# One-core decoder layer with a grouped MoE: the router picks by ranks, the first picks are split around gate's first half, and the end of the program moves into the branch taken

## The chip, the cores and the metric
The kernel runs on one core of a Trainium2 chip. The metric is the device time of one execution in microseconds (us), here the median over runs; a profile of one execution gives the rows that are quoted. Engines are named as the profile names them: PE (TensorE, with PEld for its weight loads), DVE (VectorE), ACT (ScalarE), POOL (GpSimd) and SP (SyncE, which issues the large transfers).

## The reference
One layer on 256 tokens of width 1024, all in f32: three token mixers (differential attention, HGRN2, cross-attention) with gates and one output projection, then a group-limited top-2 mixture of experts and a final norm. What the change touches is the second part:

```python
scores = jax.nn.sigmoid(jnp.dot(t, w_router, ...))        # 256 x 16
sel = scores + router_bias
grp = sel.reshape(-1, N_GROUPS, EXPERTS_PER_GROUP)        # 4 groups of 4
grp_score = jnp.sum(lax.top_k(grp, TOP_K)[0], axis=-1)    # best two of a group
best = jnp.argmax(grp_score, axis=-1)
...
_, idx = lax.top_k(jnp.where(in_group, sel, -jnp.inf), TOP_K)   # 2 experts of the best group
wts = take_along_axis(scores, idx); wts = wts / sum(wts)
for e in range(16):
    a = silu(t @ w_gate[e]) * (t @ w_up[e])               # 1024 -> 512
    y = y + (a * combine[:, e:e+1]) @ w_down[e]           # 512 -> 1024
...
return rmsnorm(x, g_final)
```

Router logits and norms use `t = rmsnorm(x, g_ffn)`, x being the stream behind the mixers.

## The kernel before
The mixers fill the first 297 us and are not touched. Weights of the experts are 96 MB (16 experts, three matrices of 2 MB each), and every one is loaded once, in halves of 1 MB, into nine slots of 2 MB in SBUF (`slot0` to `slot7`, and `slot8` in two pieces). SP issues the transfers in one fixed order, `load_quad`. In front of each it waits until the products of the experts before have read the half slot that it overwrites (semaphore `half_done`, which PE raises once for each half of each matrix). A number `m` counts matrices: six for each pair of experts, two gates, two ups, two downs. `m` 0 to 7 and half of what follows are loaded while the mixers still run.

Behind the mixers comes a serial stretch. `turn_x2` transposes the new x, `logits` multiplies it with the router's weights. DVE adds the squares of x (which ACT made, `ss_half`) and takes the inverse root by Newton steps on 128x2 numbers (`root`), ACT makes the scores (`scores_ready`), and DVE chooses two experts for each token, with about two dozen small instructions, each of which waits for the one before (`then`). `hot_ready` tells PE that the choice is there. Meanwhile PE runs `fill(FILL)`, products that nobody reads; they keep it busy. Then PE counts ranks (how many tokens before this one chose the same expert, `before` and `ones`), which gives each token a slot of 64 for each expert (`slot_of`, `hot_s`). The largest count goes through `routed` into a register: only if an expert has more than 64 tokens are further rounds run. With these inputs no further round is run.

Experts are worked in eight pairs of two, each with 64 slots. `pick` gathers the tokens of two pairs by 32 products (`xn_hi`, `xn_lo` in two rounded parts) in four chunks of two k blocks; ACT copies each chunk to `picked`. `enter` multiplies gate (kind 0) and up (kind 1), in halves h of four k blocks, `leave` down, and `scatter` brings the two experts' results to banks 4 and 5, which DVE adds to x (`add_scatter`). Between them lie ACT's sigmoid, DVE's products (`sig`), and transposes.

At the end DVE reads the count into a register (`value_load`), compares it and jumps over the code of the further rounds, and so does ACT. Then ACT squares x, DVE takes the root, and both scale x by it into `final`, one 128 rows each. SP stores it in two pieces.

## Time and profile before

| | |
|---|---|
| median of 3 runs | 540.91 us (540.3 to 542.05) |
| profiled execution, own time | 543.67 us |
| profiled execution, span | 541.6 us |
| PE busy | 505.3 us (93% of the span) |
| DVE, ACT, POOL busy | 260.0, 197.2, 114.4 us |
| moved by DMA | 149.25 MB, mean 276 GB/s |
| mean granted clock of PE | 0.973 of full speed |

The span runs from the first to the last thing that the profiler saw; the own time of that execution is 2.1 us longer, and the profiled execution is slower than the median. A granted clock of 1.00 is 2.4 GHz and 0.50 is 1.2 GHz.

### The profile page before, as it was taken

The page shows a single profiled execution, that of the slowest core. Times are in us where ns is not written, and L with a number is a line of the kernel's source. Part 1 is how long each engine was busy: PE and PEld are TensorE (multiplying, and loading weights), DVE is VectorE, ACT ScalarE, POOL GpSimd, SP SyncE. Part 2 cuts the span into 40 slices and gives each one's busy share as a digit, 9 for nine tenths or more (in the row PEclk, how much of TensorE's full clock was granted, in tenths as well). Part 3 has the DMA queues.
Part 4 walks back from the last instruction along what each step waited for, and adds up shares of the span by engine and source line. Part 5 has one row for each costly group of instructions (what it writes and reads, how often), then busy time and mean ns, then how long its engine had stood idle before and what let it go on. Part 6 is the DMA issues. An engine that isn't in the chain of part 4 may idle for free.

```text
span 541.6 us, 7223 instructions
## 1 busy us (share of the span) xinstructions
PE 505.3 (93%) x2882; PEld 342.0 (63%) x2882; DVE 260.0 (48%) x470; ACT 197.2 (36%) x309; POOL 114.4 (21%) x75
## 2 busy tenths in 40 slices
PE   6988999998999999999999898999999999998890
PEld 6976899878987888888887553353335344432240
DVE  2965487688556768744752721221323142122054
ACT  4764543434444577755433520121103010301012
POOL 7642424432332534333431000000000000000000
PEclk9997999999999999999999889999999999999995
DMA  8996444444044455357586939999999999999932
GB/s 293 365 383 228 156 156 156 157 155 156 6 152 156 160 189 188 128 209 255 194 315 268 393 140 364 424 422 421 419 422 419 422 422 420 421 422 422 419 147 81
DMA packets 38142, 149.25 MB, mean 276 GB/s; under 512 B 3516, under 2 KB 5976, under 8 KB 25816
## 3 DMA queue, kind: packets, MB, share of 16 engines
q1 hardware_dynamic: 37960, 148.21, 70.5%
q8 instruction: 25, 0.41, 0.3%
q10 hardware_dynamic: 144, 0.52, 0.3%
q14 instruction: 13, 0.11, 0.1%
HBM read 147.68 MB, written 1.05 MB: 275 GB/s over the span
## 4 chain that ended last, share of the span: by engine, by line
PE 78%; DVE 8%; DMA 6%; ACT 3%; issue 3%; SPq 1%; DVEq 0%; ACTq 0%
PE bank L1169 19%; PE bank L910 10%; PE bank L912 9%; PE bank L911 9%; PE bank L1180 9%; DMA slot<-in_w_exp_up_dram 5%; PE bank L1150 3%; PE bank L902 3%; PE bank L903 2%; PE bank L904 2%; DMA slot<-in_w_in_dram 2%; PE bank L1199 1%; PE bank L940 1%; PE bank L1200 1%; DVE w_lo L416 1%
## 5 line engine op out<-in xcount | busy, mean ns | idle before, releaser
L416 POOL TENSOR_TENSOR w_lo<-slot,w_hi 128x1024 fp32r<-128x1024 f32 x42 | 103.9, 2474 | 170.4 <-ACT w_hi L611 170.4
L611 ACT ACTIVATE w_hi<-slot 128x1024 fp32r<-128x1024 f32 x84 | 88.3, 1058 | 94.5 <-PE bank L912 65.0
L1169 PE MATMUL bank<-slot,picked 128*64 128x512 f32 x448 | 112.2, 593 | 2.8 <-DMA slot<-in_w_exp_gate_dram 2.8
L416 DVE TENSOR_TENSOR w_lo<-slot,w_hi 128x1024 fp32r<-128x1024 f32 x42 | 58.6, 1397 | 32.9 <-ACT w_hi L611 32.2
L1169 PEld LDWEIGHTS bank<-slot,picked 128*64 128x64 f32 x448 | 36.4, 137 | 57.5 <-issue 57.4
L910 PE MATMUL bank<-w_hi,act_hi 128*128 128x512 f32 x176 | 72.6, 413 | 0.0
L912 PE MATMUL bank<-w_hi,act_lo 128*128 128x512 f32 x176 | 69.8, 397 | 0.0
L911 PE MATMUL bank<-w_lo,act_hi 128*128 128x512 f32 x176 | 69.6, 395 | 0.0
L1180 PE MATMUL bank<-slot,a_t 128*64 128x512 f32 x256 | 56.9, 596 | 0.5 <-ACT a_t L794 0.5
L902 PE MATMUL bank<-act_hi,w_hi 128*128 128x256 f32 x152 | 43.6, 287 | 0.2 <-DVE w_lo L416 0.2
L904 PE MATMUL bank<-act_hi,w_lo 128*128 128x256 f32 x152 | 43.0, 283 | 0.0
L903 PE MATMUL bank<-act_lo,w_hi 128*128 128x256 f32 x152 | 43.0, 283 | 0.0
L1648 DVE SCALAR_TENSOR_TENSOR down_lo<-bank,small,down_hi 128x512 fp32r<-128x512 f32 x16 | 12.0, 751 | 61.5 <-ACT down_hi L786 61.5
L1180 PEld LDWEIGHTS bank<-slot,a_t 128*64 128x64 f32 x256 | 17.9, 137 | 34.5 <-issue 33.4
L912 PEld LDWEIGHTS bank<-w_hi,act_lo 128*128 128x128 f32 x176 | 33.6, 191 | 7.5
L910 PEld LDWEIGHTS bank<-w_hi,act_hi 128*128 128x128 f32 x176 | 33.7, 191 | 6.6 <-issue 0.3
L911 PEld LDWEIGHTS bank<-w_lo,act_hi 128*128 128x128 f32 x176 | 33.7, 192 | 6.4
L1169 PE MATMUL bank<-slot_half,picked 128*64 128x512 f32 x64 | 28.3, 593 | 2.5 <-DMA slot<-in_w_exp_up_dram 2.5
L786 ACT ACTIVATE down_hi<-bank,small 128x512 fp32r<-128x512 f32 x16 | 11.0, 687 | 51.5 <-PE bank L1180 51.5
L902 PEld LDWEIGHTS bank<-act_hi,w_hi 128*128 128x128 f32 x152 | 29.1, 191 | 1.0 <-issue 0.8
L1663 DVE TENSOR_TENSOR sig<-bank,sig 128x512 f32<-128x512 f32 x8 | 5.5, 692 | 49.9 <-ACT sig L792 49.9
L903 PEld LDWEIGHTS bank<-act_lo,w_hi 128*128 128x128 f32 x152 | 29.1, 192 | 0.0
(267 smaller groups left out, 753.4 us busy)
## 6 DMA issues: line engine op xcount, KB each, us to landing
slot<-in_w_exp_gate_dram SPq DMA_DIRECT2D x32, 1024.0 KB, 15.2
slot<-in_w_exp_down_dram SPq DMA_DIRECT2D x32, 1024.0 KB, 21.3
slot<-in_w_in_dram SPq DMA_DIRECT2D x13, 2048.0 KB, 8.1
slot<-in_w_exp_up_dram SPq DMA_DIRECT2D x24, 1024.0 KB, 17.3
slot_half<-in_w_exp_up_dram SPq DMA_DIRECT2D x8, 1024.0 KB, 20.0
slot<-in_w_branch_dram SPq DMA_DIRECT2D x3, 2048.0 KB, 7.8
slot<-in_w_mem_kv_dram SPq DMA_DIRECT2D x2, 2048.0 KB, 7.9
slot<-in_w_out_dram SPq DMA_DIRECT2D x2, 2048.0 KB, 7.9
```

What stands on the lines that cost most here:

```text
L416: eng.tensor_tensor(w_lo[g % 4][:, :].rearrange(as_, n=width), src, w_hi[g % 4][:, :].bitcast(F32).rearrange(as_, n=width), ALU.subtract)\
L611: act.activation(w_hi[g % 4][:, :].rearrange(as_, n=width), src, ACT.Copy).then_inc(hi_ready, 1)
L902: pe.matmul(dst, hi[:, k, :], x_hi[:, k, :], start=(k == 0), stop=False)
L903: pe.matmul(dst, hi[:, k, :], x_lo[:, k, :], start=False, stop=False)
L904: last = pe.matmul(dst, lo[:, k, :], x_hi[:, k, :], start=False, stop=(k == KT - 1))
L910: pe.matmul(b[t][:, :], t_hi, hi[:, i, :], start=(k == 0), stop=False)
L911: pe.matmul(b[t][:, :], t_hi, lo[:, i, :], start=False, stop=False)
L912: last = pe.matmul(b[t][:, :], t_lo, hi[:, i, :], start=False, stop=(k == kn - 1))
L1150: last = pe.matmul(dst, part[:, t, k * P:(k + 1) * P], hot_s[:, t, :], start=(t == 0 and part is xn_hi), stop=(t == TT - 1 and part is xn_lo))
L1169: last = pe.matmul(b[e * SLOTS:(e + 1) * SLOTS, :], picked[:, k, s0 + e * SLOTS:s0 + (e + 1) * SLOTS], ws[e][:, j, :], start=(k == 0), sto ...
L1180: last = pe.matmul(bank[2 + c][e * SLOTS:(e + 1) * SLOTS, :], a_t[:, k, e * SLOTS:(e + 1) * SLOTS], ws[e][:, j, c * 512:(c + 1) * 512], st ...
L1648: dve.scalar_tensor_tensor(down_lo[:, cols], bank[2 + c][:, :], w_slot[p % 2], down_hi[:, cols].bitcast(F32), ALU.mult, ALU.subtract)\
```

## The change
- **Router.** Within each group of four experts every expert is compared with each other (`beats`, 128x128 numbers for 8 token-group sets of 4x4), masked to the upper triangle (`above`, a constant that POOL makes). Wins minus losses, compared with a falling row of numbers, say whether it is one of the two best; that is multiplied by whether the group is the best. Before, the best group was masked in, and a maximum was sought, taken out, and sought again.
- **Root.** `root_of_tokens` takes the first guess by one instruction, and each Newton step by two instructions with a scalar per partition and one more. The first half of the sum of squares is scaled ahead of the last x.
- **Picks.** Chunks 0 and 1 of the first picks, then gate's first half, then chunks 2 and 3, then gate's second half. DVE makes all rests of x (`rest_of_x`) ahead of the combine weights. The first pair waits for `routed` at down, no longer at gate, and the rank counts move to bank 3.
- **Loads.** In the first turn the two halves of `m` = 12 (pair 2's first gate) go between and behind the halves of `m` = 9.
- **Fill.** `FILL` goes from 5 to 7.
- **End.** The last scatter's second half uses banks 6 and 7. The count is read in the middle of the pairs. `finish` stands directly behind the comparison, in the branch that is taken when there are no further rounds. It works in halves of 512 columns: ACT squares each half behind its add, and four transfers of 256 KB store the result.

```diff
-FILL = 5
+FILL = 7
...
                     order = [(0, 0), (0, 1), (1, 0), (1, 1)]
                     if first_turn and m0 == 8:
-                        order = [(0, 0), (1, 0), (0, 1), (1, 1)]
+                        order = [(0, 0), (1, 0), (0, 1), (0, 4), (1, 1), (1, 4)]
+                    elif first_turn and m0 == 12:
+                        order = [(0, 1), (1, 1)]
...
-            for t in (1, 0):
-                sp.wait_ge(out_ready[t], 1)
-                sp.dma_start(out[0, t * P:(t + 1) * P, :], final[:, t, :]).then_inc(stored, 16)
-            sp.wait_ge(stored, 16 * TT)
+            for c in range(2):
+                cols = slice(c * HALF, (c + 1) * HALF)
+                for t in (1, 0):
+                    sp.wait_ge(out_ready[t], c + 1)
+                    sp.dma_start(out[0, t * P:(t + 1) * P, cols], final[:, t, cols]).then_inc(stored, 16)
+            sp.wait_ge(stored, 16 * 2 * TT)
...
+            def finish(before):
+
+                for n in range(4):
+                    c, t = n // 2, n % 2
+                    act.wait_ge(scat_read, before + (n + 1))
+                    act.activation(sig[:, :], x[:, t, c * HALF:(c + 1) * HALF], ACT.Square,
+                                   accum_out=ss_half[:, n:n + 1]).then_inc(squares_done, 1)
+                    act.wait_ge(squares_done, n_square[0] + n + 1)
+                act.wait_ge(root_ready, 4)
+                for c in range(2):
+                    cols = slice(c * HALF, (c + 1) * HALF)
+                    act.activation(final[:, 0, cols], final[:, 0, cols], ACT.Copy, scale=y_x[:, 0:1])\
+                        .then_inc(out_ready[0], 1)
...
+            with act.If(many < SLOTS + 1):
+                finish(4 * (PAIRS - 1))
+            with act.Else():
                 with act.Fori(1, ROUNDS) as r:
...
+            def root_of_tokens(v, y, n, ready):
+                w = small[:, 154:156]
+                dve.tensor_scalar(y.bitcast(I32), v.bitcast(I32), -0.5, float(0x5f3759df), ALU.mult, ALU.add)
+                then(dve.tensor_scalar(w, v, -0.5, None, ALU.mult))
+                for i in range(3):
+                    for t in range(TT):
+                        last = dve.scalar_tensor_tensor(n[:, t:t + 1], y[:, t:t + 1], y[:, t:t + 1], w[:, t:t + 1],
+                                                        ALU.mult, ALU.mult)
+                    then(last)
+                    then(dve.scalar_tensor_tensor(y, n, 1.5, y, ALU.add, ALU.mult))
+                dve.engine_nop().then_inc(ready, 1)
...
+            dve.tensor_tensor(beats4, sel_a.unsqueeze(2).to_broadcast(every), sel_a.unsqueeze(3).to_broadcast(every),
+                              ALU.is_gt)
             then(dve.tensor_reduce(grp, duo, AX_X, ALU.max))
+            dve.tensor_tensor(beats4, beats4, above.rearrange("p (i j) -> p i j", j=SIZE).unsqueeze(1)
+                              .to_broadcast(every), ALU.mult)
             top = first_max(grp, GROUPS, other)
+            dve.tensor_reduce(won, beats4, AX_X, ALU.add)
+            then(dve.tensor_reduce(lost, beats4.rearrange("p a i j -> p a j i"), AX_X, ALU.add))
+            then(dve.tensor_tensor(won, won, lost, ALU.subtract))
...
+            then(dve.scalar_tensor_tensor(eq.rearrange("p t (g e) -> p (t g) e", g=GROUPS), won,
+                                          float(N_EXPERTS - 2), lim, ALU.add, ALU.is_lt))
```

How the first loads behind the hole stand on SP, before (names are slot and matrix; `turned_done` and `half_done` are what it waits for):

```order
L517 DMA slot8_half0_57<-in_w_exp_up_dram 128x2048 [waits turned_done]
L517 DMA slot8_half1_58<-in_w_exp_up_dram 128x2048 [waits turned_done]
L517 DMA slot1_50<-in_w_exp_up_dram 128x2048 [waits half_done] x2
L517 DMA slot2_51<-in_w_exp_down_dram 128x2048 [waits half_done]
L517 DMA slot4_53<-in_w_exp_down_dram 128x2048 [waits half_done]
```

And in the changed kernel, from the same place:

```order
L521 DMA slot8_half1_58<-in_w_exp_up_dram 128x2048 [waits turned_done]
L521 DMA slot1_50<-in_w_exp_up_dram 128x2048 [waits half_done]
L521 DMA slot5_54<-in_w_exp_gate_dram 128x2048 [waits half_done]
L521 DMA slot1_50<-in_w_exp_up_dram 128x2048 [waits half_done]
L521 DMA slot5_54<-in_w_exp_gate_dram 128x2048 [waits half_done]
L521 DMA slot2_51<-in_w_exp_down_dram 128x2048 [waits half_done]
```

The two halves of slot5 moved ahead of the first down matrix, one of them ahead of slot1's second half.

The end of DVE's program in the changed kernel, from the last adds to the jump (`final` is the output buffer, `small` holds the sums and roots; rows of the root's turns are left out):

```order
L1695 TENSOR_TENSOR x_59<-x_59,bank6 128x512 [waits scat_done]
L1695 TENSOR_TENSOR x_59<-x_59,bank7 128x512 [waits scat_done]
L1773 COMPARE_AND_BRANCH
L1754 TENSOR_TENSOR final_119<-x_59,gain_87 128x512 [waits scat_read,gfin_loaded]
L1758 TENSOR_SCALAR small_96<-small_96 128x2 [waits squares_done]
L1754 TENSOR_TENSOR final_119<-x_59,gain_87 128x512 [waits dve_step]
L1760 SCALAR_TENSOR_TENSOR small_96<-small_96 128x2 [waits squares_done]
...
L1764 SCALAR_TENSOR_TENSOR final_119<-x_59,small_96,gain_87 128x512 x2
L1773 UNCONDITIONAL_BRANCH
L1776 UNCONDITIONAL_BRANCH
```

Before, the same place had the load of the count and the comparison directly behind the adds, with the code of the further rounds behind them:

```order
L1641 TENSOR_TENSOR x_59<-x_59,bank4 128x512 [waits scat_done]
L1641 TENSOR_TENSOR x_59<-x_59,bank5 128x512 [waits scat_done]
L1698 TENSOR_LOAD ints_101 [waits routed]
L1699 COMPARE_AND_BRANCH
L1700 UNCONDITIONAL_BRANCH
L1702 TENSOR_SCALAR p_da_89<-p_da_89 128x32
```

The final work stands in line behind the comparison now, and the far jump behind the work.

## Rows read from the trace of the kernel before

**Rows 1.** Busy time of each engine in two stretches, with clock, DMA share, GB/s.

```profile
core 0: us, PE busy (x) PEld busy (x) DVE busy (x) ACT busy (x) POOL busy (x), PEclk, DMA share, GB/s
...
311.00:330.00 19.00, 18.93 (x94) 9.80 (x94) 5.03 (x14) 3.95 (x9) 0.00 (x0) 0.90 0.51 182
330.00:495.00 165.00, 163.25 (x802) 68.05 (x798) 41.86 (x73) 27.02 (x51) 0.00 (x0) 1.00 1.01 421
```

**Rows 2.** The page's groups of gate and up products, with idle time before them.

```profile
L1169 PE MATMUL bank<-slot,picked 128*64 128x512 f32 x448 | 112.2, 593 | 2.8 <-DMA slot<-in_w_exp_gate_dram 2.8
...
L1169 PE MATMUL bank<-slot_half,picked 128*64 128x512 f32 x64 | 28.3, 593 | 2.5 <-DMA slot<-in_w_exp_up_dram 2.5
```

**Rows 3.** The chain that ended last, its end: start, length, what.

```profile
484.71 26.02 DMA slot<-in_w_exp_up_dram
...
528.68 2.89 issue
...
534.05 0.18 DVE small L1276
```

**Rows 4.** Stretches with the granted clock (the figure behind POOL).

```profile
308.00:310.00 2.00, 1.91 (x9) 1.91 (x10) 1.57 (x5) 0.00 (x0) 0.00 (x0) 0.51 0.96 406
...
314.00:316.00 2.00, 2.00 (x16) 2.00 (x14) 1.48 (x5) 1.36 (x4) 0.00 (x0) 0.78 0.05 20
...
505.00:510.00 5.00, 3.65 (x16) 1.26 (x16) 0.69 (x1) 0.35 (x1) 0.00 (x0) 1.00 1.01 418
```

**Rows 5.** Instructions in order of time, router and ranks, PE and DVE.

```profile
301.74 4.03 PE L1059 MATMUL bank<-masks,ident 128*128 128x448 f32 x10
...
303.45 0.19 DVE L1570 TENSOR_TENSOR p_da<-p_da 128x24 f32<-128x24 f32 x1
303.55 0.17 DVE L1571 TENSOR_TENSOR p_da<-p_da 128x16 f32<-128x16 f32 x1
...
304.86 0.36 DVE L1579 TENSOR_SCALAR p_da<-p_da 128x4 f32<-128x4 f32 x2
...
307.65 0.38 DVE L1591 SCALAR_TENSOR_TENSOR p_da<-p_da 128x16 f32<-128x16 f32 x2
...
308.09 0.61 PE L1132 MATMUL bank<-p_da,p_da_t 128*128 128x16 f32 x2 [2.33 <-DVE p_da L1591]
...
309.81 0.69 DVE L1619 TENSOR_TENSOR hot_s<-p_da_t,p_da 128x512 fp32r<-128x512 f32 x1
...
310.42 1.24 DVE L1600 SCALAR_TENSOR_TENSOR xn_lo<-x,small,xn_hi 128x256 fp32r<-128x256 f32 x2
```

**Rows 6.** The chain that ended last, the last eight picks before gate.

```profile
316.29 1.18 PE bank L1150 x8
```

**Rows 7.** Instructions in order of time: a pick's copy, gate and up, the issue.

```profile
313.83 0.84 ACT L777 ACTIVATE picked<-bank,small 128x256 f32<-128x256 f32 x2 [6.24 <-PE bank L1150]
...
317.40 13.95 PE L1169 MATMUL bank<-slot,picked 128*64 128x512 f32 x64
...
321.12 3.76 SPq L517 DMA_DIRECT2D slot<-in_w_exp_up_dram x2
```

**Rows 8.** The line of the loads: issue at 327.9, its landing, and landings 352 to 376.

```profile
L517 SPq DMA_DIRECT2D slot<-in_w_exp_down_dram x1: 328/328/328, 327.9 to 327.9; - x1
DMA to landing us min/median/max: 5.5/5.5/5.5
...
DMA to landing us min/median/max: 9.0/14.6/16.9
```

**Rows 9.** Instructions in order of time: half squares, last adds, output issues.

```profile
284.94 0.63 ACT L687 ACTIVATE tmp<-x 128x512 f32<-128x512 f32 x1 [2.32 <-DVE x L1362]
...
285.70 0.63 ACT L687 ACTIVATE tmp<-x 128x512 f32<-128x512 f32 x1
...
527.48 1.28 DVE L1641 TENSOR_TENSOR x<-x,bank 128x512 f32<-128x512 f32 x2 [0.29 <-PE bank L1200]
...
537.21 0.85 SPq L529 DMA_DIRECT2D out_dram<-final  x2
```

**Rows 10.** The window in which the output's transfer ends.

```profile
540.00:541.00 1.00, 0.00 (x0) 0.00 (x0) 0.00 (x0) 0.00 (x0) 0.00 (x0) 0.50 0.64 246
```

More of the change, by code:

```diff
@@ L578, in _ @@
                                     pattern=[[1, P]], channel_multiplier=-1))
+            then(pool.memset(above, 1.0))
+            then(pool.affine_select(out=above.rearrange("p (i j) -> p i j", j=SIZE),
+                                    in_=above.rearrange("p (i j) -> p i j", j=SIZE), compare_op=ALU.is_gt, fill=0.0,
+                                    base=0, pattern=[[-1, SIZE], [1, SIZE]], channel_multiplier=0))
             pool.memset(route, 0.0).then_inc(consts_made, 1)
@@ L1136, in _, with pick @@
             pe.matmul(rk[2], ones, hot[:, 1, :], start=False, stop=True).then_inc(rank_done, 1)
-            def pick(g):
+            def pick(g, chunks=range(4)):
                 pe.wait_ge(hots_ready, g + 1)
-                for c in range(4):
+                for c in chunks:
                     if isinstance(g, int) and g == 0:
@@ L1215, in pair @@
                         if kind == 0:
+                            if p == 0 and h == 1:
+                                pick(g, (2, 3))
                             pe.wait_ge(pick_read, g * 4 + (2 * h + 2))
@@ L1247, in round_ @@
             def round_(r):
-                pick(r * (PAIRS // GROUP))
+                if not isinstance(r, int):
+                    pe.wait_ge(scat_read, r * (4 * PAIRS))
+                pick(r * (PAIRS // GROUP), (0, 1))
                 for p in range(PAIRS):
@@ L1548, in _ @@
             dve.wait_ge(squares_done, 8)
[L1549 to L1550 removed]
+            then(dve.scalar_tensor_tensor(v_x, ss_half[:, 2:4], 1.0 / D, ss_x, ALU.mult, ALU.add))
+            root_of_tokens(v_x, y_x, n_x, root_ready)
             def first_max(src, width, dst):
@@ L1634, in stage_weights, with add_scatter @@
                     .then_inc(hotc_ready, 1)
-            def add_scatter(i, c):
+            def add_scatter(i, c, last=False):
+                first = 6 if last and c == 1 else 4
                 cols = slice(c * 512, (c + 1) * 512)
@@ L1686, in _ @@
             stage_hot(0, 0)
-            rest_of_x(1)
+            for c in range(1, 4):
+                rest_of_x(c)
             then(dve.tensor_tensor(comb, score, hot, ALU.mult))
@@ L1704, in _ @@
                     round_(r)
-                dve.wait_ge(scat_read, 4 * PAIRS * ROUNDS)
-            dve.wait_ge(scat_read, 4 * PAIRS)
-            dve.engine_nop().then_inc(residual_ready, 1)
-            dve.wait_ge(gfin_loaded, 16)
-            for t in range(TT):
-                last = dve.tensor_tensor(final[:, t, :], x[:, t, :], gain[:, :], ALU.mult)
-            then(last)
-            dve.wait_ge(squares_done, 10)
-            root(ss_x, v_x, y_x, n_x, D, root_ready)
-            dve.tensor_scalar(final[:, 1, :], final[:, 1, :], y_x[:, 1:2], None, ALU.mult)\
-                .then_inc(out_ready[1], 1)
+                steps[0] = done
+                finish(4 * (PAIRS * ROUNDS - 1))
 _INS = ["x", "mem", "g_mix", "w_in", "da_lambda", "da_sub_g", "hg_lower_bounds", "hg_out_g", "g_mem",
```

101 lines of the change are left out of this document (59 added, 42 removed).

## The prediction, written before the changed kernel ran

> **What bounds the kernel now.** I read the windows first, then the page's groups, then the chain of waits. From 330 to 495 us the DMA engines have no free time (share 1.01, 421 GB/s); from 311 to 330 they are busy only half of the time (0.51), a hole of 0.49 x 19 = 9.3 us [rows 1]. In those 165 us TensorE is busy too, and nearly as tight: over the whole gate and up work it waits for weights for only 2.8 + 2.5 = 5.3 us [rows 2]. The chain that ended last leaves TensorE for a transfer that was in the queue until 510.73 us (484.71 + 26.02) [rows 3]. So the weight stream sets the end of the last pair, and whatever closes the hole before 330 us moves that end, one for one, until TensorE is the bound. Behind the last pair comes an ending with no transfer in it: 2.89 us in which VectorE waits for nothing visible (528.68 to 531.57), and the root from 534.05 on [rows 3].
>
> **Where the hole comes from.** SyncE can't refill a half slot before the gate products have read it. Gate starts at 317.40 us, SyncE's first issue is at 321.12 [rows 7], and the first for a down matrix at 327.9 [rows 8]. Before gate stand the router on VectorE, whose result lets the rank products start at 308.09 after TensorE has idled 2.33 us, and the first picks [rows 5]. After that idle time the granted clock reads 0.51, the 1.2 GHz level, and it is back only inside the window 314 to 316 (0.78) [rows 4].
>
> **Part 1, root and router.** Dependent small VectorE steps follow each other every 0.20 us (534.05 is the first of twelve that end at 536.43) [rows 3]. Two that don't depend on each other start 0.10 apart (303.45, 303.55), but two with a scalar operand per partition take 0.38 together (307.65) [rows 5]. The new root has one 0.20 step, a pair of 0.30, and three turns of 0.38 + 0.20 = 1.74, so 2.24 us against thirteen steps (one addition and the twelve) of 0.198 = 2.57: it gains 0.3. In the router everything from the group mask (304.86) to 308.05 (307.65 and its pair) goes, 3.2 us [rows 5]. It is replaced by two products over 128 numbers, two reductions over 128, a subtraction, a comparison and the last pair. No row shows 128 numbers; the nearest are 16 numbers (0.17) and 512 (0.69) [rows 5], and in proportion I take 0.3, of which 0.23 is pace when the next doesn't depend on it. That is 0.23 + 0.23 + 0.23 + 0.34 + 0.22 + 0.22 + 0.38 = 1.85, a gain of 1.35 (2.3 with the small price, none with the large one). hot_ready comes at 308.05 - 0.3 - 1.35 = 306.4.
>
> **Part 2, seven keep-warm products.** Ten records (five products) took 4.03 us from 301.74 [rows 5]; fourteen take 4.03 + 4 x 0.376 = 5.5 and end at 307.3. They outlast the router by 0.9 us, which is a loss, but TensorE no longer idles and I expect the clock to stay at 2.4 GHz. From the start of the rank products to hot_s was 1.72 us (308.09 to 309.81); six records at the low clock are in it, which I take to halve (0.21 to 0.12 each, the latter from [rows 6]), so 1.15. hot_s runs 308.4 to 309.1; rank and fill products (ten at 0.117, two at 0.376) end at 309.2.
>
> **Part 3, split picks.** Eight pick records at full clock take 1.18 us with their drain (0.12 apart) [rows 6]. Chunk 0 is done at 310.3. Chunk 1 needs VectorE's second rest, 1.24 us behind hot_s [rows 5], so it starts at 310.3 and is done at 311.4. ScalarE copies each in 0.84 [rows 7]: gate's first half can start at 312.35. It is a quarter of the 64 records that take 13.95 us, 3.43 each quarter at the pace of 0.2145, with 0.15 of drain: done at 315.9, and SyncE issues at 316.1 where it issued at 321.12. The picks for the second half then stand **in front of** gate's second half: sixteen records (1.9), the last drain and copy, in all about 3.0 us, so that half starts at 318.75 where it started at 320.83. TensorE gains 2.1 us here and not 5.
>
> **Part 4, the order of the loads.** SyncE waits in order. Now slot5 (pair 2's gate) comes between the two halves of slot1, so the first half of gate frees 2 MB of transfers, not 1. Second-half issue: 318.75 + 3.43 + 0.15 + 0.14 = 322.5. The transfer issued at 327.95 into an empty queue landed 5.5 us later [rows 8]; it is the third behind the hole, and with it the stream is full. Before, then, the third landed at 327.95 + 5.5 = 333.45. Now the third is slot1's second half, close behind the second, so a little less than 5.5: 322.5 + 5.35 = 327.85. The same number of transfers is left behind it, so the stream ends **5.6 us** earlier. Two bounds on that. TensorE frees slots only 2.1 us earlier, so queues get thinner by 3.5; the thinnest later on was a landing of 9.0 us, against 5.3 for an empty queue [rows 8], which caps the gain at 2.1 + 3.7 = 5.8. And TensorE in the last pair has 5.3 + 2.1 = 7.4 us to give, enough. From below: if the next load (now at 342.1) finds the queue dry, or the router gains nothing, it is 4.5.
>
> **Part 5, the end.** In the old clock: VectorE's adds of 0.64 [rows 9] run from 526.0; with banks 6 and 7 TensorE needn't wait for the first one and the last add ends at 528.5, not 528.7. The reading of the count is done in pair 4, under weight products that keep TensorE busy. If the branch that falls through costs about 0.1, ScalarE squares halves behind each add, 0.76 apart when back to back (284.94, 285.70) [rows 9] and 0.80 with a wait: 526.65 to 529.85, the last two of four held by ScalarE, not by VectorE. VectorE's gain products fit beside. Then v, pair, three turns: root at 532.2. Halves on both engines, 0.64 each as the adds: the first output issue at 532.95 where it was 537.21 [rows 9]. The 1 MB left then was landed at about 540.65 (the DMA share of 540 to 541 is 0.64 [rows 10]), 3.44 later; four issues of 0.43 keep up with 0.62 us of data each, so landed at 536.4. The far jump is now behind the work, beside the output's transfer. Gain **4.2 us**; 3.6 if smaller pieces land 0.6 later.
>
> Page "Runtime: NRT & Kernel Launch", Instruction fetch mechanics, of the Trainium skill says that a taken branch whose target is outside the fetched pages waits for a fetch; the 2.89 us [rows 3] fit that, and a branch that falls through would be spared. Its page "Advanced Engine Details and Errata", Control Flow Timing, puts a compare-and-branch at about 108 ns; by that alone the 2.89 us would not be the branch's, and the end would gain only 1.3. No run here shows which.
>
> **Sum.** 5.6 + 4.2 = 9.8 us. The profiled execution's span is 541.6 and its own time 543.67, 2.8 above the median of 540.91; the sum makes it 531.8 and 533.9, and against the median **531.1**.
>
> **Rivals.** *The gap at the end stays* (a compare-and-branch costs it, taken or not): 2.9 less, 534.0. For it: only a jump that was taken is in the trace. Against: the work now follows in line. 8%. *The stream is paced by TensorE's frees, not by its start*: the chain of waits is TensorE's from 330 to 484 us, and slots come free only 2.1 us earlier; then 2.1 + 4.2 = 6.3, 534.6. Against: the share of 1.01 [rows 1]. 12%. *The fill doesn't hold the clock*, or it falls at the new waits of about 1 us before each half of gate: gate's first half then takes 6.9 us instead of 3.4, 534.6. For: 2.33 us of idle time were enough. Against: in the last pair TensorE idles 1.35 of the 5 us from 505 to 510 and the clock reads 1.00 [rows 4]. 8%. *Slower than before*: the same fall, but lasting. Half a clock costs TensorE half of the time that it lasts. TensorE alone would end at 2.1 + 5.3 + 4.2 = 11.6 us under the old end, so above the old time plus 0.3% (1.6 us) it takes 26 us at 1.2 GHz; the fall of before lasted 6 to 7 [rows 4]. It gives 543 if it lasts 28 us (540.9 - 11.6 + 14 = 543.3). 3%.
>
> **Numbers.** As forecast 66%, its own range 530.0 to 532.6 (4.5 and 3.6 from below, 5.8 and 4.5 and a better router from above). The three rivals in between, 28%, lie at 534.0 to 534.6. The other 3% is for gains both small. A measurement here can tell about 0.3%, 1.6 us. All but the last rivals are faster by more: faster 0.93, same 0.04, slower 0.03. The range, 529.6 to 534.8, leaves out the slow case and some of the tails.
>
> **What would show it.** hot_ready near 306.4 and no idle time of TensorE before the rank products; the granted clock 1.00 from 306 on; gate's first half at 312.4, its second at 318.8; SyncE's issues at 316.1 and 322.5; the DMA share of 311 to 330 near 0.8; the wait for up weights of the last pair ending near 505.1; less than 0.3 us between VectorE's last add and its next work; four squares behind the adds; the first output issue 4.3 us nearer to the last add. I'm wrong if the stream shows new holes behind 330 us, if clock or gap stay, or if the 128-number products cost over 0.5 us each.

## The result, and the profile after

| | before | after |
|---|---|---|
| median of four runs each | 541.48 us; 540.91 without one of 584.27 | 535.18 us (534.07 to 537.23) |
| ratio of the fast runs, 95% interval | | 0.9887 (0.9843 to 0.9931) |
| profiled execution: span, own time | 541.6, 543.67 us | 533.0, 534.82 us |
| mean granted clock | 0.973 | 0.985 |

The execution of 584.27 us is a slow run and is left out of the comparison. The changed kernel is faster by 5.7 us, and by 5.3 and 6.0 in two later series (e1, e15). I had forecast 9.8, so the kernel came out at 535.2 where I wrote 531.1 (529.6 to 534.8). The profiles show nearly every step at its forecast moment; what failed is what I took off from where.

**A common zero.** The mixers end at slightly different moments, so I count from the last mixer's first addition to x for its second half of columns, the **mark**: 297.26 us before, 296.10 after. Its row in the trace of the changed kernel, in order of time (start, length, engine, line, idle time ahead in brackets):

```profile
296.10 1.28 DVE L1410 TENSOR_TENSOR x<-x,bank 128x512 f32<-128x512 f32 x2 [8.51 <-PE bank L939]
```

**The front.** The rows of the changed kernel that answer to [rows 5 to 7], 1.16 us earlier by the clock of the trace:

```profile
303.74 0.29 DVE L1634 TENSOR_REDUCE p_da<-p_da 128x32 f32<-128x128 f32 x1
303.94 0.37 DVE L1635 TENSOR_REDUCE p_da<-p_da 128x32 f32<-128x128 f32 x1
...
304.79 0.38 DVE L1641 SCALAR_TENSOR_TENSOR p_da<-p_da 128x16 f32<-128x16 f32 x2
...
305.94 0.29 PE L1159 MATMUL bank<-p_da,p_da_t 128*128 128x16 f32 x2
...
306.94 0.69 DVE L1672 TENSOR_TENSOR hot_s<-p_da_t,p_da 128x512 fp32r<-128x512 f32 x1
...
311.00 3.65 PE L1196 MATMUL bank<-slot,picked 128*64 128x512 f32 x16 [0.93 <-ACT picked L787]
...
314.72 0.33 SPq L521 DMA_DIRECT2D slot<-in_w_exp_up_dram  x1
...
317.68 4.51 PE L1196 MATMUL bank<-slot,picked 128*64 128x512 f32 x20 [0.93 <-ACT picked L787]
...
321.40 0.33 SPq L521 DMA_DIRECT2D slot<-in_w_exp_up_dram  x1
```

No idle time stands ahead of the ranks (L1159), where [rows 5] had 2.33. In the old clock (plus 1.16) gate's first half starts at 312.16 (forecast 312.35), its second at 318.84 (318.75), SyncE issues at 315.88 and 322.56 (316.1, 322.5). The instructions over 128 numbers took 0.29 and 0.37, where I took 0.3. The third transfer behind the hole, issued at 321.40, landed 4.7 us later, and the windows answer to [rows 1] and [rows 4]:

```profile
DMA to landing us min/median/max: 4.7/4.7/4.7
```

```profile
core 0: us, PE busy (x) PEld busy (x) DVE busy (x) ACT busy (x) POOL busy (x), PEclk, DMA share, GB/s
...
306.00:308.00 2.00, 2.00 (x15) 1.56 (x14) 1.61 (x4) 0.12 (x1) 0.00 (x0) 1.00 1.01 426
308.00:310.00 2.00, 2.00 (x16) 1.72 (x14) 2.00 (x5) 0.84 (x2) 0.00 (x0) 1.00 1.01 426
...
311.00:330.00 19.00, 17.18 (x86) 7.11 (x86) 2.82 (x10) 2.40 (x6) 0.00 (x0) 1.00 0.79 301
330.00:495.00 165.00, 164.10 (x805) 68.06 (x804) 42.27 (x74) 27.32 (x51) 0.00 (x0) 1.00 1.01 419
```

The clock stays at 1.00, the share of the hole rose from 0.51 to 0.79 (forecast near 0.8). Behind it the share is full, but the rate is 419 and not 421 GB/s.

**The end.** The chain that ended last in the changed kernel answers to [rows 3]:

```profile
479.12 26.07 DMA slot<-in_w_exp_up_dram
...
522.39 0.69 DVE x L1695
523.08 0.03 issue
...
523.18 0.69 DVE final L1754
...
526.60 0.17 DVE small L1316
```

The wait for the last up weights ends at 505.19, 506.35 in the old clock: 4.4 us earlier than before and not 5.6. The gap behind the last add shrank from 2.89 to 0.03. ScalarE's halves and SyncE's four issues (answering to [rows 9]), and the windows of the output's transfer (answering to [rows 10]):

```profile
521.31 0.63 ACT L821 ACTIVATE sig<-x 128x512 f32<-128x512 f32 x1 [1.41 <-DVE x L1695]
...
523.58 0.63 ACT L821 ACTIVATE sig<-x 128x512 f32<-128x512 f32 x1
...
527.58 2.08 SPq L535 DMA_DIRECT2D out_dram<-final  x4
```

```profile
528.00:529.00 1.00, 0.00 (x0) 0.00 (x0) 0.21 (x1) 0.24 (x1) 0.00 (x0) 0.50 0.58 211
529.00:530.00 1.00, 0.00 (x0) 0.00 (x0) 0.00 (x0) 0.00 (x0) 0.00 (x0) 0.50 0.96 352
530.00:531.00 1.00, 0.00 (x0) 0.00 (x0) 0.00 (x0) 0.00 (x0) 0.00 (x0) 0.50 1.04 387
531.00:532.00 1.00, 0.00 (x0) 0.00 (x0) 0.00 (x0) 0.00 (x0) 0.00 (x0) 0.50 0.33 111
```

### The profile page after: what moved, and what is told of

Same layout as the page of the kernel before. It is cut to its first block, busy times and chain, and to the rows that moved or that the text cites. A ratio compares the mean times of both kernels' runs of the same rounds, so it can differ in the third digit from the quotient of the medians.

```text
span 533.0 us, 7239 instructions
## 1 busy us (share of the span) xinstructions
PE 502.8 (94%) x2886; PEld 339.6 (64%) x2886; DVE 259.1 (49%) x465; ACT 198.0 (37%) x314; POOL 115.0 (22%) x77
## 4 chain that ended last, share of the span: by engine, by line
PE 79%; DVE 8%; DMA 6%; ACT 3%; issue 2%; SPq 1%; ACTq 0%; DVEq 0%
PE bank L1196 18%; PE bank L937 10%; PE bank L939 10%; PE bank L938 9%; PE bank L1207 9%; DMA slot<-in_w_exp_up_dram 5%; PE bank L1177 3%; PE bank L929 3%; PE bank L930 3%; PE bank L931 3%; DMA slot<-in_w_in_dram 2%; PE bank L1086 1%; PE bank L1227 1%; PE bank L967 1%; PE bank L1228 1%
## 5 line engine op out<-in xcount | busy, mean ns | idle before, releaser
L804 ACT ACTIVATE a_t<-bank 128x512 f32<-128x512 f32 x8 | 4.8, 598 | 65.9 <-PE bank L1254 65.9
```

## The experiments

All times below are medians beside runs of the kernel before on the same chip; the ratio is to those. Three columns come from the one profile of each kernel, in us behind its mark: when gate's two halves start (its first and its 17th product), when the third transfer behind the hole has landed, and **leaves**, the end of the last recorded weight load of a down product (the last such product ends 0.9 us later). The tail from there to the end of the span is 18.0 us with the old ending and 14.3 to 15.0 with the new one (e4 16.4, e9 15.4).

| kernel | gate's halves | third landing | leaves | median us | ratio |
|---|---|---|---|---|---|
| before, first profile | 20.14, 23.62 | 36.19 | 226.27 | | |
| after | 14.90, 21.58 | 30.03 | 222.13 | 535.18 | 0.9887 |
| e1, changed again | 14.91, 21.60 | 30.12 | 221.73 | 536.06 | 0.9897 (0.9868, 0.9926) |
| e2, before + 7 fills | 18.33, 21.82 | 34.24 | 224.44 | 541.14 | 0.9992 (0.9976, 1.0008) |
| e3, down early | 14.91, 21.60 | 30.01 | 221.97 | 535.60 | 0.9883 (0.9855, 0.9910) |
| e4, jump taken | 14.91, 21.60 | 29.98 | 221.74 | 536.32 | 0.9908 (0.9879, 0.9936) |
| e5, before again | 18.59, 22.07 | 33.93 | 224.70 | 542.13, one run | |
| e6, before a third time | 18.46, 21.95 | 33.72 | 224.45 | 540.52, one run | |
| e7, late load | 14.91, 21.60 | 30.24 | 222.07 | 535.68 | 0.9890 (0.9855, 0.9924) |
| e8, new end alone | 18.41, 21.90 | 33.65 | 224.37 | 538.16 | 0.9930 (0.9904, 0.9957) |
| e9, two stores | 14.91, 21.60 | 30.21 | 221.43 | 535.74 | 0.9883 (0.9861, 0.9904) |
| e10, old load order | 14.91, 21.60 | 33.54 | 224.16 | 538.43 | 0.9930 (0.9905, 0.9956) |
| e11, whole picks | 16.25, 19.74 | 32.01 | 221.95 | 535.56 | 0.9878 (0.9851, 0.9905) |
| e12, waits in the fill | 18.40, 25.10 | 34.38 | 226.25 | 540.21 | 0.9976 (0.9958, 0.9993) |
| e13, whole picks + 5 fills | 15.80, 19.29 | 29.93 | 220.03 | 534.43 | 0.9853 (0.9828, 0.9877) |
| e14, new order + new end | 18.41, 21.90 | 32.43 | 222.56 | 536.61 | 0.9912 (0.9886, 0.9938) |
| e15, changed, a third time | 14.91, 21.60 | 30.03 | 221.60 | 535.16 | 0.9878 (0.9843, 0.9912) |
| e16, e13's kernel again | 15.79, 19.27 | 29.60 | 219.95 | **533.03** | 0.9846 (0.9812, 0.9880) |
| e17, changed, 5 fills | 14.45, 21.13 | 29.71 | 220.96 | 536.47 | 0.9902 (0.9868, 0.9935) |

### e1: the changed kernel again

> The changed kernel once more, to size the whole step. The profile pair says: 4.2 us by the weight stream and 3.3 us by the ending, 7.5 in all, with 1.2 us of the 8.6 in the span coming from the mixers, which the change leaves alone. Theory A (the two traces compared are typical): 7 to 8 us faster, ratio 0.986 to 0.987. Rival (the first timing is right and the trace flatters): 6 us, 0.989.

536.06 us, 5.3 below the kernel before on that chip. Gate's halves and the third landing agree with the first profile's to 0.1 us, leaves to 0.4.

### e2: seven fill products alone, on the kernel before

```diff
-FILL = 5
+FILL = 7
```

> The kernel before with seven keep-warm products in the place of five, nothing else. Theory A (the clock fell because TensorE idled 2.3 us, and a shorter idle time of 0.8 us keeps it): granted clock 1.00 through ranks and picks, gate starts 3 to 3.5 us earlier against the last addition to x in front of the router, SyncE's first issue too, and the kernel is about 3 us faster. Rival (the clock falls for another reason, for example because the rank products are small): the clock still reads 0.50 behind the ranks and the time is the same within 0.3%.

541.14 against 541.37 us, ratio 0.9992: no difference. Its profile shows the clock whole, with 0.82 us of idle time ahead of the ranks, and gate's first half 1.8 us earlier than in the first profile of before; yet nothing of that is in the median. Was the front of that first profile not what most executions do? e5 and e6 look at that. Against their profiles e2's gate starts only 0.1 to 0.3 us earlier: its ranks come no earlier, and in the middle of its picks, at the full clock, TensorE waits for VectorE's rests of x.

```profile
311.88 0.39 PE L1150 MATMUL bank<-hot_s,xn_hi 128*128 128x256 f32 x1 [0.81 <-DVE xn_lo L1600]
```

### e5 and e6: the kernel before, two more profiles

> The kernel before, unchanged, for a second profile. Its 17 timed runs lie at 539.9 to 544.2; the one profiled so far took 543.67 and had the lowest mean clock (0.973). Theory B (the fall of the clock behind the router is not in every execution: the 2.3 us of idle time are near the edge, and a typical execution keeps 2.4 GHz): if this execution takes 541 us or less, its clock reads 1.00 in the 6 us behind the ranks and gate starts 18.3 us behind the last addition to x, where it was 20.1; if it takes 543 or more, the clock reads 0.5. Rival A (the clock falls each time and the spread comes from the mixers): 0.5 there whatever the time.

> The same kernel once more, to see how often: theory B expects at least one of the two with the clock at 1.00 behind the router and gate 18.3 us behind the last addition to x; rival A expects 0.5 and 20.1 us in both.

The same 2.33 us of idle time, and the clock falls in both, as the rival had it, but gate starts near the 18.3 us of the theory: the fall comes later and lasts for less of the ranks and picks. Windows of e5, then of e6, clock behind POOL's figure:

```profile
310.00:312.00 2.00, 2.00 (x9) 1.59 (x8) 1.93 (x6) 0.00 (x0) 0.00 (x0) 0.58 0.98 414
312.00:314.00 2.00, 2.00 (x12) 2.00 (x11) 1.93 (x5) 0.84 (x2) 0.00 (x0) 0.57 1.03 434
314.00:316.00 2.00, 1.93 (x17) 1.76 (x15) 1.37 (x5) 1.68 (x4) 0.00 (x0) 1.00 0.07 29
```

```profile
308.00:310.00 2.00, 2.00 (x10) 1.43 (x10) 1.97 (x5) 0.00 (x0) 0.00 (x0) 0.80 0.97 410
310.00:312.00 2.00, 2.00 (x12) 2.00 (x10) 1.86 (x7) 0.84 (x2) 0.00 (x0) 0.50 1.05 442
312.00:314.00 2.00, 2.00 (x15) 1.95 (x15) 1.78 (x6) 1.27 (x4) 0.00 (x0) 0.85 0.28 115
```

In the first profile the ranks themselves ran at 0.51 and the clock came back inside 314 to 316 [rows 4]; gate's first half started 20.14 us behind the mark, here 18.59 and 18.46. The third landing is at 33.93 and 33.72 where it was at 36.19, leaves at 224.70 and 224.45 where it was at 226.27. The saving that I read off that profile was partly this one execution's own lateness.

### e3: is the queue dry behind the third landing?

In the changed kernel the landings behind the third fall back: they come 6.2 us earlier than in the first profile of before up to the 28th transfer, 5.1 at the 30th, 4.7 at the 40th. Here SyncE gets two more transfers ahead of that place.

```diff
+                    elif first_turn and m0 == 14:
+                        order = [(0, 2), (1, 2), (0, 0), (0, 1), (1, 0), (1, 1)]
+                    elif first_turn and m0 == 16:
+                        order = [(0, 1), (1, 1)]
```

> The changed kernel, with one down matrix of pair 2 (both halves; its slot is free since pair 0's down) loaded ahead of pair 2's up matrices in the first turn. In the changed kernel the transfer of pair 2's first up half landed 3.96 us behind the one before it and not 2.49, since SyncE waited for pair 1's gate. Theory A (the stream ran dry there, and that is what took 1.2 us of the forecast gain): no such gap, the last weights land 1.2 us earlier and the kernel is 1.0 to 1.3 us faster than the changed one. Rival (the gap is made up for later, by TensorE's frees): the same within 0.3 us.

535.60 us, as the changed kernel, and the spacing of 3.97 us instead of 2.49 still stands at the 30th transfer, now with 8.8 us of transfers queued ahead of it. An empty queue isn't the reason for that gap.

### e4 and e7: the branch at the end

e4 puts `finish` behind the further rounds again, so that the jump is taken; ScalarE alike.

```diff
-            with dve.If(many < SLOTS + 1):
-                finish(4 * (PAIRS - 1))
-            with dve.Else():
+            with dve.If(many > SLOTS):
                 with dve.Fori(1, ROUNDS) as r:
...
+                finish(4 * (PAIRS * ROUNDS - 1))
+            with dve.Else():
                 steps[0] = done
-                finish(4 * (PAIRS * ROUNDS - 1))
+                finish(4 * (PAIRS - 1))
```

> The changed kernel with the branches the other way round: the further rounds stand in line, and the final work of ScalarE and VectorE stands behind a jump that is taken; the count is still read in the middle. Theory A (the 2.9 us were the jump): VectorE idles 2.8 us between its last addition and the gain product, and the kernel is 2.5 to 2.9 us slower than the changed one. Rival (the 2.9 us were the reading of the count into a register): no gap, the same time.

e7 leaves the branch in line and reads the count behind the last add, as before; ScalarE alike.

```diff
-                if p == PAIRS // 2:
-                    dve.wait_ge(routed, 1)
-                    many = dve.value_load(ints[0:1, 0:1])
                 pair(0, p)
+            dve.wait_ge(routed, 1)
+            many = dve.value_load(ints[0:1, 0:1])
```

> The changed kernel with the reading of the count into a register back at the end, in front of the comparison that falls through. With the jump taken instead, VectorE idled 2.0 us behind its last addition where 0.03 stood. Theory (the 2.9 us of before are 2.0 of jump and 0.9 of the reading): 0.8 to 1.0 us of idle time here, the kernel 0.5 to 1.0 us slower than the changed one. Rival (the reading is hidden under the additions): no gap.

The chain of e4 behind the last add, then that of e7:

```profile
522.09 0.68 DVE x L1695
522.77 1.99 issue
524.77 0.02 DVEq L1751
```

```profile
522.93 0.56 DVE x L1694
523.48 0.03 issue
```

The jump alone brings 1.99 us back. The late read costs nothing by itself: it runs beside the adds. So 2.0 of the 2.89 us [rows 3] belong to the taken jump; the other 0.9 appears in neither, and load and jump together, as before, weren't tried on the new ending. In the profile e4's first output issue is 2.0 us later behind the last add, and the end of the span 1.5 (11.51 against 10.00 in e1). In the medians e4 is only 0.3 us behind e1 where I expected 2.5 to 2.9; an interval of 1.6 us either way leaves 1.5 open, so what the jump costs is shown by the chain and not by the time.

### e8: the new ending alone

The front is taken back to that of before: fill, router, root, picks, VectorE's rests of x and the order. The later wait for `routed` and the bank of the rank counts stay new.

```diff
-FILL = 7
+FILL = 5
...
-                        order = [(0, 0), (1, 0), (0, 1), (0, 4), (1, 1), (1, 4)]
-                    elif first_turn and m0 == 12:
-                        order = [(0, 1), (1, 1)]
+                        order = [(0, 0), (1, 0), (0, 1), (1, 1)]
```

> The new ending alone: router, root in front of it, fill of 5, whole picks, order of the loads as before. By the profile pair the ending is worth 3.25 us from the last down product to the end of the span. Theory B: 3.0 to 3.5 us faster than the kernel before, which leaves about 2.3 us for everything in front, since typical executions of before did not pay for the clock. Rival A (in front are 4.2 us): the same 3.3 here, but then the whole should have been 7.5.

538.16 us, 3.1 below the kernel before in its call (541.24), 3.8 by the ratio. Leaves is at 224.37, as in e5 and e6. The ending is worth 3.1 to 3.8 us, not 4.2.

### e9: two stores

```diff
-            for c in range(2):
-                cols = slice(c * HALF, (c + 1) * HALF)
-                for t in (1, 0):
-                    sp.wait_ge(out_ready[t], c + 1)
-                    sp.dma_start(out[0, t * P:(t + 1) * P, cols], final[:, t, cols]).then_inc(stored, 16)
...
+            for t in (1, 0):
+                sp.wait_ge(out_ready[t], 2)
+                sp.dma_start(out[0, t * P:(t + 1) * P, :], final[:, t, :]).then_inc(stored, 16)
```

> The changed kernel with the result stored in two transfers of 512 KB (whole rows, each when both halves are ready) in the place of four of 256 KB. In the changed kernel the issues stretch over 1.65 us and the end of the span is 3.8 us behind the last. Theory (four issues on one queue are the limit, and the early start is lost again): first issue 5.2 us behind the last addition, second 0.5 later, end 3.85 behind it, 9.55 against 9.95, so 0.4 us faster. Rival (starting early pays): 0.5 us slower.

The first issue comes 5.16 us behind the last add (4.50 in the changed kernel) and the span ends 5.37 behind it, so 10.53 from the last add against 9.93 in the first profile after and 10.00 and 9.59 in e1 and e15. The theory said 9.55 and failed. The ratio, 0.9883, is that of the changed kernel (0.9878 to 0.9897). The window in which its transfers are at full pace:

```profile
530.00:531.00 1.00, 0.00 (x0) 0.00 (x0) 0.00 (x0) 0.00 (x0) 0.00 (x0) 0.50 1.02 406
```

Two issues take 0.82 us where four take 2.08, and yet the end is as far behind the first issue (5.37 against 5.42). So the number of issues isn't what holds the data back, and what does stays open. In the profiles four stores end 0.5 to 0.9 us nearer to the last add; the medians don't tell the two apart.

### e10: the old order of loads

The changed kernel with `order = [(0, 0), (1, 0), (0, 1), (1, 1)]` for `m0` = 8 and the usual one for 12.

> The changed kernel with the loads in their order of before. Then only 1 MB is free behind gate's first half: transfer 19 behind the mark waits for gate's second half. By the working of the prediction a hole of about 2.5 us more at 317 to 320, so the last weights land 2.5 us later, 2.3 to 2.5 us slower than the changed kernel, near the kernel with the new ending alone (538.2). Rival (the stream is paced later by something else): less than 1 us.

538.43 us: all of the front's gain is gone (e8: 538.16), although gate's first half and SyncE's first issue are as early as in the changed kernel. Third landing 33.54, as before.

### e11: the first picks in one piece

```diff
-                            if p == 0 and h == 1:
-                                pick(g, (2, 3))
...
-                pick(r * (PAIRS // GROUP), (0, 1))
+                pick(r * (PAIRS // GROUP))
```

> The changed kernel with the four chunks of picks in one piece ahead of gate again; the order of the loads stays new. Gate's first half starts about 3.0 us later (14.9 + 1.9 of records + 0.9 of copy, less what overlaps), its second half directly behind it, 0.2 to 1.0 us earlier than in the changed kernel. Theory (the first issue sets the stream): 1 to 2 us slower. Rival (the second half's issue sets it): same within 0.5 us, or faster.

535.56 us, ratio 0.9878, the same as with split picks. Gate's first half 1.35 us later, its second 1.9 earlier, and still the third landing comes 2.0 later. Its first transfer behind the hole landed 7.0 us behind its issue, 5.1 and 5.4 in e16 and e13; I come back to that.

### e12: are the gaps those of TensorE's code?

The trace has a queue that carries TensorE's code in pieces of 16 KB. In e1, e3 and the kernels of before one such piece comes 2 to 4 us ahead of the late landing of the 29th or 30th transfer; in the first profile after it comes 0.7 us behind it. e12 adds, behind each of the seven fill products, 24 waits on semaphores long since raised (`done` is their list), to shift the pieces.

```diff
                     pe.matmul(bank[4][:, 0:448], ident[:, :], masks[:, :], start=True, stop=True)
+                    if n == FILL:
+                        for s_ in done:
+                            pe.wait_ge(s_, 1)
```

> The changed kernel with 83 more TensorE instructions that only wait for semaphores long raised, between the keep-warm products. They change no work, but the 16 KB fetches of TensorE's own code come 83 instructions sooner. In every profile a fetch stood at 321 to 323 us, within 5 us ahead of two transfers that landed 3.1 to 4.1 us behind the one before, not 2.49, and one at 348 to 352 ahead of another. Theory C (a fetch beside a running stream delays it by 1 to 2 us): the fetch now falls at about 314 us, in the hole, the gaps at transfers 20 and 21 vanish, and the last weights land 1 to 2 us earlier against the mark; the gap at 28 or 29 moves. Rival (the gaps belong to the restart of the stream after the hole): they stay at 20 and 21.

The waits stood between the fills and stretched them, so the ranks came 3.4 us later than in the changed kernel and the median, 540.21, says nothing on the question. One of its fill products with the idle time ahead of it, which come every 1.35 us where they came every 0.75:

```profile
306.36 0.99 PE L1090 MATMUL bank<-masks,ident 128*128 128x448 f32 x2 [0.39 <-issue]
```

The pieces fell at 343.7 and 366.4 and the landings showed gaps at 345.8 and 371.6, while the one at the 29th transfer shrank from 1.5 to 0.6 us. The theory wanted the last weights 1 to 2 us earlier, and with the late ranks that can't be told. The moved gaps fit the code pieces and don't prove them.

### e13, e14: what is left of the front's parts together

e13 is the changed kernel with e11's edit and `FILL = 5`. e14 is e8 with the new order.

> The changed kernel with five keep-warm products and the first picks in one piece, so that of the front only the new router and root and the order of the loads are left, and the new ending. Theory 1 (the two left out are worth nothing together, as each was alone): rank products about 9.1 us behind the mark, with about 1.1 us of idle time ahead of them; last weights read about 222.0 behind the mark; 535.6 us. Rival (the shorter idle time still lets the clock fall): granted clock of 0.5 in one window between 306 and 314, gate's first half at over 17 us behind the mark, last weights read about 223.5, 537 us.

> The kernel before with the new order of the loads and the new ending; router, root, picks and fill as before. Theory 1 (the stream's start sets its end, so the router's 1.7 us count in full once the order is there): last weights read about 223.7 us behind the mark, 537.4 us. Rival (the order alone carries the front's gain, the router gives nothing that arrives at the end): last weights read about 222.0, 535.8 us. Rival 2 (order and router only work together): 224.3 and 538.2 us, as with the new ending alone.

e13: 534.43 us, ratio 0.9853, and leaves at 220.03, 1.6 to 2.1 earlier than with split picks and seven fills. e14: 536.61, leaves 222.56. So the order alone takes leaves from 224.37 to 222.56, and router and root on top of it another 2.5. Gate's first half comes 2.6 earlier with them: 1.7 by earlier ranks, the other 0.9 by the clock (1.00 throughout in e13; 0.81, 0.50, 0.84 from 308 to 314 in e14) and by VectorE's rests of x, which stand earlier in e13. How the 0.9 divides isn't shown; the clock alone gave 0.1 to 0.3 in e2.

### e15, e16, e17: split or fill, side by side on one chip

e15 is the changed kernel, e16 is e13's, e17 is the changed kernel with `FILL = 5`.

> The changed kernel once more, beside the next two on one chip. Its second issue of the front (gate's second half) 25.3 us behind the mark and only 0.6 to 2.2 us ahead of the landing before it, so the third landing comes 3.9 to 4.2 us behind that one; last weights read 221.5 to 222.1 behind the mark; 535.9 us.

> The kernel of e13 once more (first picks in one piece, five keep-warm products, all else as changed). Theory (gate's second half 2.7 us earlier keeps the queue filled: issue 23.0 us behind the mark, 4.5 us ahead of the landing before it, no gap behind the first landing): last weights read 220.0 behind the mark, 1.3 us faster than the changed kernel, 534.5 us. Rival (that profile was luck, as both parts alone gave nothing): 535.8 us, and gaps at other places.

> The changed kernel with five keep-warm products, picks split. Theory (the split costs the queue its fill, the fills cost 0.35 us): ranks 9.1 behind the mark, gate's first half 14.5, its second 21.2, third landing about 29.7 with a gap ahead of it, 535.6 us. Rival (the two fill products are what is worth 1.3 us): 534.5 us.

535.16, **533.03** and 536.47 us. e16 is 2.1 us faster than the changed kernel by the medians (1.9 by the means of the six runs each, 0.6 to 3.1 by their spread) and 8.2 faster than before; it beats both. Five fills with the split gain nothing (e17), and whole picks with seven fills gained nothing either (e11). So it takes both: neither the split alone nor the fills alone is shown to be the cost. What the profiles show is how the queue fares. SyncE's first issue behind the hole and its third, in e15 and then in e16, both with a mark near (297.19 and 296.29):

```profile
315.82 0.33 SPq L521 DMA_DIRECT2D slot<-in_w_exp_up_dram  x1
...
322.51 0.33 SPq L521 DMA_DIRECT2D slot<-in_w_exp_up_dram  x1
```

```profile
315.80 0.33 SPq L521 DMA_DIRECT2D slot<-in_w_exp_up_dram  x1
...
319.23 0.33 SPq L521 DMA_DIRECT2D slot<-in_w_exp_up_dram  x1
```

The second half of gate frees the third transfer 6.7 us behind the first issue in e15, 3.4 in e16. Two transfers are 5 us of data, so in e15 the third is issued only 0.7 us ahead of the second's landing, when the queue is nearly dry; the windows, e15 and then e16 (share and GB/s at the end):

```profile
322.00:324.00 2.00, 2.00 (x13) 0.57 (x9) 0.69 (x1) 0.60 (x1) 0.00 (x0) 1.00 0.66 135
324.00:326.00 2.00, 2.00 (x12) 0.71 (x10) 0.00 (x0) 0.00 (x0) 0.00 (x0) 1.00 0.83 348
326.00:328.00 2.00, 2.00 (x12) 0.71 (x10) 0.00 (x0) 0.00 (x0) 0.00 (x0) 1.00 0.92 332
```

```profile
322.00:324.00 2.00, 2.00 (x12) 0.71 (x10) 0.00 (x0) 0.00 (x0) 0.00 (x0) 1.00 0.99 418
324.00:326.00 2.00, 2.00 (x10) 0.43 (x6) 0.00 (x0) 0.00 (x0) 0.00 (x0) 1.00 1.04 438
326.00:328.00 2.00, 0.99 (x8) 0.73 (x6) 0.77 (x2) 0.30 (x1) 0.00 (x0) 1.00 0.99 418
```

With five fills the ranks wait 0.64 us for the router, and the clock stays at 1.00: the row of e16.

```profile
305.43 0.40 PE L1159 MATMUL bank<-p_da,p_da_t 128*128 128x16 f32 x2 [0.64 <-DVE p_da L1639]
```

## Why the prediction was right in direction and too large in size

**What bounds it: right, but not one for one.** The share behind 330 us stayed at 1.01, and the wait for the last weights moved with the start of the stream, but less: 3.7 us at the third landing, 2.7 at leaves (Part 4).

**Part 1, router and root: right.** The last pair of the router ended at 305.17, 306.33 in the old clock, for 306.4.

**Part 2, fills: right in the trace, wrong in worth.** Ranks began at 307.1 in the old clock (forecast 307.3), rank to hot_s took 1.00 (1.15), the clock stayed. But I took the clock of [rows 4] as what the kernel does, where it was one execution's. Seven fills alone are worth nothing (e2), and with the new router five are enough: in e13, e16 and e17 the ranks follow 0.64 us of idle time and the clock stays.

**Part 3, split picks: right to 0.2 us in the moments, and a gain of 0.4 and not 2.1.** I reckoned "TensorE gains 2.1 us here" for the second half of gate, against [rows 7]; against e5, e6 and e8 it gains 0.3 to 0.5 (21.6 us behind the mark against 22.07, 21.95 and 21.90). The split hands back most of what the router had won for that half, and e16, without it, has it at 19.27.

**Part 4, order of loads: the step that failed, by its size.** The third landing was forecast at 327.85, 30.59 behind the mark, and came at 30.03, better by 0.5 (4.7 us behind its issue and not 5.35). The 5.6 us were counted from 36.19 (333.45 in the trace), and there the kernel before usually stands at 33.8 (mean of e5, e6 and e8's front): 2.4 of the 5.6 weren't there to be won. Behind the third landing another 1.0 is lost: three profiles of the changed kernel have that landing 3.7 us before the usual one (30.06 against 33.8), but leaves only 2.7 (221.8 against 224.5). Late landings at the 22nd transfer (the fourth behind the hole: 0.7 us in e1, 1.0 in e15) and at the 40th (0.5 in e1 and in the first profile) do most of that; the one at the 29th or 30th (1.1 to 1.5) the kernels of before have too. So 5.6 + 0.5 - 2.4 - 1.0 = 2.7. Why landings come late there stays open (see below). Within the front, the order is the part without which nothing arrives (e10).

**Part 5, the end: right but for the stores.** Last add to first output issue: 3.9 us nearer (8.37 in e5 and e6, 8.45 in the first profile, 4.50 after), and the last add 0.38 nearer to the last weights, 4.3 in all, as forecast; the gap went (2.89 to 0.03). But from the first output issue to the end of the span it is 5.1 to 5.5 us instead of 4.4: "four issues of 0.43 keep up with 0.62 us of data each" failed. They took 2.08 us in all and the data moved at 211, 352, 387 and 111 GB/s in its four windows, but e9 shows that fewer issues don't mend it. The lower case that I had named, 3.6, was closer: it measures 3.3 in the profiles (leaves to the end of the span, 18.0 before, 14.8 after), 3.1 to 3.8 in e8.

**Sum.** 2.7 + 3.3 = 6.0 us; the three pairs of medians gave 5.7, 5.3 and 6.0. Of the 3.8 us that are missing from 9.8, 2.4 are the late execution, 1.0 was lost behind the third landing and 0.9 at the end, less the 0.5 that the third landing did better. The error that carried most was to take a saving worked out against an execution 2.8 us above the median, from a part of it that was itself late, off the median in full. I had written the 2.8 us down and asked of no row whether it lay in the very stretch that the change shortens; had I laid them there, the sum would have been 540.91 - (9.8 - 2.8) = 533.9, and a range as wide around it would have held the result. That would have been a little luck too: the execution was 2.4 us late at the third landing, but 1.8 at leaves. (The low end of the forecast's own range, gains of 4.5 and 3.6, gives 532.8 and not 532.6.)

**Rivals.** The gap at the end did not stay (e7 and the chain). The fill did hold the clock. *The stream is paced by TensorE's frees*, at 12%, gave 6.3 us and 534.6, nearest to the result, but by luck: against e5, e6 and e8 the frees of the second half come only 0.3 to 0.5 us earlier, and leaves 2.7. e15 against e16 shows the sound part of it: with gate's second half 2.3 us earlier, leaves comes 1.65 earlier (221.60, 219.95) even though SyncE's first issue is 0.9 later. It isn't the frees over the whole stream that pace it (the share is 1.01 behind 330 us); the second free behind the hole counts, though not alone, as e11 has it 1.9 us earlier and gains nothing.

**The branch.** The same branch costs 1.99 us when taken (e4) and 0.03 when it falls through (e7, and the chain after). The Trainium skill states in "Runtime: NRT & Kernel Launch", Instruction fetch mechanics, that a taken branch to a target outside the fetched pages waits for a fetch; the two figures agree with that, though no row of the chain names the fetch. The Trainium skill's page "Advanced Engine Details and Errata", Control Flow Timing, gives about 108 ns for a compare-and-branch; for this jump the measured 1.99 us decides.

**Open.** Which traffic makes the gaps at the 29th or 30th transfer: e3 excludes an empty queue, e12 fits code pieces of TensorE without proving them. In e11 a piece lay at 318.5 us, 0.1 us behind the first issue of the hole, and that transfer took 7.0 us; e16 had it at 316.5, 0.7 behind its own, and 5.1. That is one pair of profiles, and argued. In e1 and e15 a piece lies at 25.8 and 25.6 us behind the mark, just behind the third issue (25.3), and the third and fourth landings come late; in e13 and e16 it lies at 20.4 and 20.2, and the landings from the second to the 29th transfer keep their 2.49 us. So e15 against e16 moves a code piece as well as the second free, and no run parts the two. Of the 2.89 us at the end 0.9 isn't assigned.

## What to carry to other kernels

Before a saving is taken off a median, see whether the profiled execution is late and where: two more profiles of the same kernel, set side by side from a common mark, showed that a quarter of the forecast gain was that execution's own. When work in front of a queue is split so that its first part ends earlier, ask when the last part ends that frees the next transfers: e15 had its first issue 0.9 us earlier than e16, e16 its third 2.4 us earlier, and e16 was faster by 2.1. Parts that each give nothing alone (whole picks, five fills) may still give together, so the version with all such parts removed is worth a run.

## What the runs showed of the hardware

- After the same 2.33 us of TensorE's idle time the clock fell from 2.4 to 1.2 GHz in every profile of the old front, but at different moments: at the first rank product in one, 1.9 to 2.4 us behind it in four others (e5, e6, e8, e14). There it was back 3.4 us after the fall, in the first profile 6.8. It didn't fall after 0.64 (e13, e16, e17) or 0.82 us (e2).
- A far jump that is taken cost VectorE 1.99 us; in line the same comparison cost 0.03.
- 24 waits on semaphores already raised, behind each product of the fill, stretched these from 0.75 to 1.35 us each (e12).
- From the first to the last byte, four stores of 256 KB moved the output's 1 MB in 3.7 us in the first profile after, in 3.2 in e15; two of 512 KB took 2.8 in the old ending and 3.45 in the new (e9).
- With 1 MB transfers one behind another at 2.49 us, single ones came 0.5 to 1.5 us late at one to four places behind the hole in every profile, also with over 6 us of transfers queued (e3, e11).
